# A new merge order for the step threads of a decoder block on eight cores

## The chip, the cores and the metric

The kernel runs on the 8 cores of one Trainium2 chip. The cores exchange nothing: each computes its own 2,048 tokens. The metric is the device time of one execution, in microseconds, of the slowest core, as the median of several runs.

## The reference, cut to what matters

```python
x = x + 0.5 * swiglu(rmsnorm(x, ffn1_norm), w_gate1, w_up1, w_down1)
h = rmsnorm(x, mix_norm)
glu_a, glu_b, q, k, v, g_conv, g_attn = jnp.split(h @ w_in, bounds, axis=-1)
u = causal_depthwise_conv(glu_a * sigmoid(glu_b), dw_w, dw_b)        # width 31
conv_out = silu(layernorm(u, ln_g, ln_b)) @ w_proj
attn_out = sliding_window_gqa_sinks(rope(q), rope(k), v, sinks) @ w_o  # window 128
merged = sigmoid(g_conv + gb_conv) * conv_out + sigmoid(g_attn + gb_attn) * attn_out
x = x + merged @ w_out
x = x + 0.5 * swiglu(rmsnorm(x, ffn2_norm), w_gate2, w_up2, w_down2)
return rmsnorm(x, final_norm)
```

D is 1024, the SwiGLU width is 2816 (22 chunks of 128), there are 16 query heads and 4 key/value heads of 64, and x is 2 x 8192 x 1024 float32.

## The kernel before, in words

A core holds its tokens with channels on the 128 partitions, as four tiles of 512 tokens (0 to 3) and a halo of 128 tokens ahead of them (H, written -1). Weights stream through eight SBUF slots `ws`: from the float32 inputs `wall` and `wd` by GpSimd's DMA queue when a block is first used, and from bf16 copies `wac` and `wdc` by SyncE's queue afterwards.

All work is cut into 807 steps, and each engine's program is one loop over the same list of steps (`for st in steps`), in which it emits its own part of each step. So the list sets the program order of all five engines at once, and an engine that waits in one step holds up everything behind it in its own queue. The steps that the text names are:

- `gu f t b`: gate and up products of FFN f, tile t, chunk b (16 matmuls, L607); ScalarE takes the activation and VectorE multiplies. `dn f t dc`: the down product (22 matmuls, L642); VectorE adds it to X (L962), ScalarE squares (L767), GpSimd sums the squares (L1113).
- `n1 t`: the sum of squares ahead of FFN 1, as 8 matmuls against ones (L618) on squares that ScalarE makes in `n1s t` (L792); `n1x` scales. `n3`, `n4` and their `n3x`, `n4x` are the norms ahead of FFN 2 and at the end, each one L626 product, two table loads and two functions on ScalarE, and L936 or L943 on VectorE.
- `glu t cc`: the two halves of a GLU chunk (16 matmuls). `uin` loads windows of it for the convolution, `conv t cc` convolves (32 matmuls, L681); VectorE takes it out of PSUM (L1014) and GpSimd sums it and its square.
- `at t k`: step k of the attention of a tile, pipelined over 16 units of four heads. It transposes probabilities made some steps earlier (L692, on even k; it needs GpSimd's `Pr`, L1160), computes the scores of unit k (L705) and the output product (L718, on odd k; it needs VectorE's masked copy `PT`, L1050, of the transposes one step earlier).
- `lns`, `lnb`, `lna i`: the layer norm behind the convolution, passed between VectorE (L1070, L1074), GpSimd (L1167) and ScalarE. `gin`, `gout`, `wo`: the gates and the output projections.

`Threads` writes eleven sequences of steps, one to a letter: F, H and G are FFN work (H and G are FFN 1 of the halo and of tile 1), N, P and O the norms, X loads, M the mixer's projections, C the convolution, A the attention, T the rotary tables. The string `ORDER` merges them: a letter takes the next step of its thread, and a number ahead of it takes so many. Within a thread the order is fixed. `Plan` then hands out PSUM banks, temporary tiles and weight slots in the order of the merged list, so that a moved step can take another bank or slot, and a weight's DMA is issued at the step behind the last use of its slot's former block.

Of the kernel before, what the change touches and what calls it, by code (L numbers as in the profile page):

```python
# [110 lines left out]


ORDER = """
6N3X3F6NF3HNH3NF2NHF2G2HGF4GHGFGXF2HFHG2FG2FGHG2HFH2XHF4G2H4F2HT3G2FH2G2H2FGH4TG4TN3T2HT2F6TG2FTNGHGF2NG2HG2NF
HG2MF3MF4M2F5MF7MF2MF2MAFMA2FACMA2CF3MA2CM2C2M2A2M2CAM2CMCAF2CFACA2FCAX3FCA2C2FCAC2F2CA2FAMA3CMACFACA6MT5M6TM
2T10MF4M4PTM3FMF4M2F5MF3MA2CMA2MA2FA3CACMCA2M3A6CAFCFAC2FAC2F2CA2FAFCFAXC2FACFA4FA5C3FCFCAFAM2FMFMOM4OTXT2M2T
2M2TNT3M4N2TN5MFMT7M2FM3F5M2F6MF3M2F2MAMA2CFA2MACMA3CFA2CA2M3CAMFA3CFAFAFCFAXC2F2CA2FAPC2FCAC2FAPCF2P2CA2C2FCF
2M2A2FACFMF2M3TF3M4T4M3T4MF8M2F4MFMFM2F9M2F3MCA2FAMAFCFCAC3MCA2CAMAM3CAF2CA2FA2CAPC3FACAFCA3CF2PFCPA2C2FAC4FA
2CM2FA3OFMC2OACFA14M2F7MFM3FM15F4P3F2O5F2O18FO9FO2F2O3F7O
"""  # L120


# [1257 lines left out]
```

## Time and profile before

| | us |
|---|---|
| median of 3 runs (1654.49 to 1657.05) | 1655.36 |
| profiled execution, span of the slowest core (core 0) | 1656.0 |
| spans of the eight cores | 1645.2 to 1656.0 |
| TensorE busy on core 0 | 1595.9 |
| VectorE, ScalarE, GpSimd busy | 761.7, 556.0, 481.1 |

The profiled execution has no device time of its own beside its span. The span lies 0.6 us over the median of the runs and inside their extent, so that what lies around the span is small here.

### The profile page before, as it was taken

The page shows a single profiled execution, that of the slowest core. Times are in us where ns is not written, and L with a number is a line of the kernel's source. Part 1 is how long each engine was busy: PE and PEld are TensorE (multiplying, and loading weights), DVE is VectorE, ACT ScalarE, POOL GpSimd, SP SyncE. Part 2 cuts the span into 40 slices and gives each one's busy share as a digit, 9 for nine tenths or more (in the row PEclk, how much of TensorE's full clock was granted, in tenths as well). Part 3 has the DMA queues.
Part 4 walks back from the last instruction along what each step waited for, and adds up shares of the span by engine and source line. Part 5 has one row for each costly group of instructions (what it writes and reads, how often), then busy time and mean ns, then how long its engine had stood idle before and what let it go on. Part 6 is the DMA issues. An engine that isn't in the chain of part 4 may idle for free.

```text
span 1656.0 us, 28011 instructions; the slowest of 8 cores (1645.2 to 1656.0 us)
## 1 busy us (share of the span) xinstructions
PE 1595.9 (96%) x9238; PEld 749.7 (45%) x9238; DVE 761.7 (46%) x1277; ACT 556.0 (34%) x1277; POOL 481.1 (29%) x542
## 2 busy tenths in 40 slices
PE   5999999999999998999999999999998999999997
PEld 2545555544444443444444444444443444444445
DVE  2322233455773446674444676632447673213222
ACT  4311122433441424353434344413333352221212
POOL 0111123233352343534131243413315541202002
PEclk9999999999999999999999999999999999999999
DMA  8999779889578579896753673556579776435647
GB/s 196 208 211 175 142 130 173 205 192 237 174 179 200 180 194 216 191 195 130 247 186 130 198 205 108 178 169 174 161 210 235 147 248 194 151 124 173 197 125 244
DMA packets 114748, 303.56 MB, mean 183 GB/s; under 512 B 14320, under 2 KB 38128, under 8 KB 114416
## 3 DMA queue, kind: packets, MB, share of 16 engines
q1 hardware_dynamic: 94496, 234.41, 45.3%
q0 software_dynamic: 19392, 66.27, 26.4%
q8 instruction: 79, 1.29, 0.3%
q10 hardware_dynamic: 720, 1.09, 0.2%
q14 instruction: 61, 0.50, 0.1%
HBM read 307.09 MB, written 67.17 MB: 226 GB/s over the span
## 4 chain that ended last, share of the span: by engine, by line
PE 83%; DMA 6%; DVE 4%; issue 3%; POOL 2%; ACT 1%; SPq 0%; DVEq 0%; ACTq 0%; POOLq 0%
PE ps L607 57%; PE ps L642 15%; PE ps L741 3%; PE ps L681 2%; DMA wac<-ws 2%; PE psb L607 2%; DMA ush<-uT 1%; PE psb L705 1%; DMA S<-xT 1%; PE ps L692 1%; PE ps L718 1%; DMA ws<-wdc 1%; DVE xnF L936 1%; POOL acc L1113 1%; DVE cq L1070 1%
## 5 line engine op out<-in xcount | busy, mean ns | idle before, releaser
L607 PE MATMUL ps<-xnF,ws 128*128 128x512 bf16 x2464 | 550.3, 381 | 6.9 <-DMA ws<-wall 4.1
L607 PEld LDWEIGHTS ps<-xnF,ws 128*128 128x128 bf16 x2464 | 238.4, 98 | 304.2 <-issue 29.8
L607 PE MATMUL ps<-xnM,ws 128*128 128x512 bf16 x1568 | 354.6, 380 | 0.1
L642 PE MATMUL ps<-Hb,ws 128*128 128x512 bf16 (+2 forms) x1408 | 275.4, 355 | 5.5 <-DMA ws<-wdc 2.6
L607 PEld LDWEIGHTS ps<-xnM,ws 128*128 128x128 bf16 x1568 | 151.6, 98 | 183.2 <-issue 7.8
L811 ACT ACTIVATE tm<-ps 128x512 f32<-128x512 f32 (+1 forms) x198 | 109.9, 558 | 368.4 <-PE ps L607 362.7
L642 PEld LDWEIGHTS ps<-Hb,ws 128*128 128x128 bf16 x1408 | 130.4, 98 | 145.5 <-issue 14.7
L950 DVE TENSOR_TENSOR Hb<-tm,ps 128x512 bf16<-128x512 f32 x96 | 65.8, 687 | 222.4 <-PE ps L607 207.0
L1113 POOL TENSOR_TENSOR acc<-acc,tm 128x512 f32<-128x512 f32 (+2 forms) x63 | 75.3, 1196 | 303.2 <-ACT tm L767 294.1
L607 PE MATMUL ps<-cq,ws 128*128 128x512 bf16 (+2 forms) x992 | 143.0, 298 | 0.0
L767 ACT ACTIVATE tm<-X 128x512 f32<-128x512 f32 (+2 forms) x91 | 54.1, 596 | 212.8 <-DVE X L962 180.5
L962 DVE SCALAR_TENSOR_TENSOR X<-ps,X 128x512 f32<-128x512 f32 (+2 forms) x72 | 44.9, 629 | 160.5 <-PE ps L642 160.4
L607 PEld LDWEIGHTS ps<-cq,ws 128*128 128x128 bf16 x992 | 75.2, 98 | 66.7 <-issue 3.6
L1160 POOL TENSOR_TENSOR Pr<-S,sm 128x512 bf16<-128x512 f32 x64 | 67.1, 1048 | 129.4 <-DVE sm L1022 129.4
L871 ACT ACTIVATE S<-S,sm 128x129 f32<-128x129 f32 x256 | 99.2, 391 | 12.8 <-DVE sm L1042 12.6
L1098 POOL DMA_DIRECT2D ws<-wall x77 | 43.1, 561 | 206.9 <-PE ps L607 134.2
L1081 DVE SCALAR_TENSOR_TENSOR tm<-tm,ps 128x512 f32<-128x512 f32 x64 | 43.7, 687 | 120.9 <-PE ps L607 120.9
L1172 POOL TENSOR_TENSOR cq<-tm 128x512 bf16<-128x512 f32 x32 | 41.1, 1284 | 188.1 <-DVE tm L1081 188.1
L896 ACT ACTIVATE tm<-ps,hcols_sb 128x512 f32<-128x512 f32 x64 | 43.3, 685 | 126.5 <-PE ps L607 125.8
L681 PE MATMUL ps<-RR,ws 128*32 128x512 bf16 x1024 | 62.8, 391 | 1.4 <-DMA RR<-ush 0.9
L1040 DVE TENSOR_REDUCE sm<-S 128x4 f32<-128x516 f32 x64 | 44.2, 691 | 40.9 <-POOL S L1154 33.1
L1167 POOL TENSOR_TENSOR cq<-cq,lnA 128x512 f32<-128x512 f32 x32 | 49.1, 1536 | 45.3 <-DVE cq L1070 41.4
(162 smaller groups left out, 1543.6 us busy)
## 6 DMA issues: line engine op xcount, KB each, us to landing
ws<-wac SPq DMA_DIRECT2D x225, 512.0 KB, 4.6
ws<-wall POOLq DMA_DIRECT2D x77, 512.0 KB, 9.8
wac<-ws SPq DMA_DIRECT2D x70, 512.0 KB, 7.9
ws<-wdc SPq DMA_DIRECT2D x80, 352.0 KB, 3.6
RR<-ush SPq DMA_DIRECT2D x128, 135.0 KB, 5.5
ws<-wd POOLq DMA_DIRECT2D x48, 352.0 KB, 7.7
wdc<-ws SPq DMA_DIRECT2D x32, 352.0 KB, 8.2
X<-xT SPq DMA_DIRECT2D x28, 256.0 KB, 9.8
```

Source lines behind the costliest of these rows:

```text
L607: m = mul(p[:, 0:N], lhsT=w[:, c, sub * 128:sub * 128 + 128], rhs=rhs[:, c, 0:N], start=c == 0, stop=c == 7)
L642: m = mul(p[:, 0:N], lhsT=w[:, j, :], rhs=h[:, fc, lo:hi], start=fc == 0, stop=fc == NFC - 1)
L681: m = mul(p[32 * g:32 * g + 32, :], lhsT=w[:, cc % 2, g, 32 * j:32 * j + 32], rhs=RR[:, cc % NRR, g, 4 * j:4 * j + NT], start=j == 0, stop ...
L741: m = mul(p[:, :], lhsT=w[:, c, dc % 2 * 128:dc % 2 * 128 + 128], rhs=merged(c), start=c == 0, stop=c == 7)
L767: f_(out=out[:, 0:N], in_=src, func=AF.Square).then_inc(sq.h, sq.mark(*name))
L811: f_(out=out[:, 0:N], in_=bank("g", f, t, b)[:, 0:N], func=func, scale=scale).then_inc(th.h, th.mark(f, t, b))
L871: f_(out=S[:, u % 3, h, 0:129], in_=S[:, u % 3, h, 0:129], func=AF.Exp, scale=0.125, bias=sm[:, u % 4, 1, h:h + 1], accum_out=sm[:, u % 4, ...
L950: tt(out=h_of(f, t)[:, b, 0:N], in0=y[:, 0:N], in1=bank("u", f, t, b)[:, 0:N], op=ALU.mult).then_inc(hk.h, hk.mark(f, t, b))
L962: stt(out=x, in0=bank("dn", f, t, dc)[:, 0:N], scalar=0.5, in1=x, op0=ALU.mult, op1=ALU.add).then_inc(xk.h, xk.mark("dn", f, t, dc))
L1113: tt(out=a[:, 0:N], in0=a[:, 0:N], in1=tile("sq", *st)[:, 0:N], op=ALU.add).then_inc(ak.h, ak.mark(*st))
L1160: tt(out=Pr[:, u % 4, :, :], in0=S[:, u % 3, :, 0:128], in1=sm[:, u % 4, 3, :].rearrange("p (h k) -> p h k", k=1).to_broadcast([128, 4, 128]),
L1167: tt(out=y, in0=y, in1=lnA[:], op=ALU.add).then_inc(lz.h, lz.mark(t, cc))
```

## The change

Only the string `ORDER` is replaced. The threads, the steps and the instructions of a step stay, so each engine does the same work in another order; banks, temporary tiles and weight slots follow. The string differs in many characters because the new one also spells some merges anew; two lines of it as they were and as they are:

```diff
 ORDER = """
-6N3X3F6NF3HNH3NF2NHF2G2HGF4GHGFGXF2HFHG2FG2FGHG2HFH2XHF4G2H4F2HT3G2FH2G2H2FGH4TG4TN3T2HT2F6TG2FTNGHGF2NG2HG2NF
+5NXN2X2F6NF3HNHNF2NF2NHF2G2HGF4GHGFGXF2HFHG2FG2FGHG5HF2XF4GH4F2HT3G2FH2G2H2FGH4TG4TN3T2HT2F6TG2FTNGHGF2NG2HG2N
...
-2CM2FA3OFMC2OACFA14M2F7MFM3FM15F4P3F2O5F2O18FO9FO2F2O3F7O
+AC4FA2CM2FA3OFMC2OACFA14M2F7MFM2FM14FPFPF2P3F2O5F2O16FO13FO2F2OF7O
 """
```

In steps, the moves that the prediction speaks of are these.

- Start: `n1s H` and `n1 H` (and `n1x H`) stand one `gu` earlier, behind `gu 0 0 1` and not behind `gu 0 0 2`.
- Tile 0, convolution stage: `glu H 6` goes ahead of `at 0 5`; `conv 0 4` goes two steps back.
- Tile 0, gates: `at 0 17` goes ahead of `lna 0 5` to `lna 0 7` and `gin 0 1`; `at 0 18` ahead of `lna 0 8`, `lna 0 9` and `dn 0 2 2`.
- Tile 1, convolution stage: `at 1 6` goes ahead of `glu 1 7`; `gu 1 0 5` and `at 1 9` go ahead of `conv 1 3`; `conv 1 5` goes behind `at 1 10`.
- Tile 3, convolution stage: `at 3 4` and `conv 3 1` go ahead of `glu 3 5`; `conv 3 3` behind `gu 1 1 18`; `conv 3 4` behind `gu 1 1 21` and `at 3 9`; `dn 1 1 0` comes right behind `conv 3 6`, and `at 3 11` between `dn 1 1 0` and `dn 1 1 1`. Behind `lns 3`, `n3x 1 2` and `n3x 2 2` go ahead of `lna 3 0` and `lna 3 1`.
- End: `n4 3` goes from behind `dn 1 4 2` to behind `dn 1 4 4`, `n4x 0 3` and `n4x 1 3` to behind `dn 1 4 6`.
- Elsewhere: three `gu` of the halo ahead of `gu 0 0 14`; `gu 1 0 1` two `q` steps back; `n3 1`, `n3 2` with `n2 3`, and `n3 3` one `gu` earlier; some `n3x` and `n4x` a step or two earlier.

TensorE's rows at the very start; `xnF` is the normed input of tile 0, `cq` here that of the halo, `xnM` that of tile 1, and rows with `ones_sb` are the `n1` sums.

```order
 L618 MATMUL ps<-xnF,ones_sb 128x512 x8
-L607 MATMUL ps<-xnF,ws 128x512 x48
+L607 MATMUL ps<-xnF,ws 128x512 x32
 L618 MATMUL ps<-cq,ones_sb 128x128 x8
 L607 MATMUL ps<-xnF,ws 128x512 x16
 L607 MATMUL ps<-cq,ws 128x128 x64
 L618 MATMUL ps<-xnM,ones_sb 128x512 x8
-L607 MATMUL ps<-xnF,ws 128x512 x16
+L607 MATMUL ps<-xnF,ws 128x512 x32
```

Sixteen products of tile 0 have moved from ahead of the halo's sum to behind that of tile 1.

TensorE's rows at the gates of tile 0; L692 is the transpose of `at 0 16` and `at 0 18`, L718 the output product of `at 0 17` and `at 0 19`, L607 a `gin`, L642 `dn 0 2 2`.

```order
 L692 MATMUL ps<-ident_sb,Pr 128x128 x8
-L607 MATMUL ps<-xnM,ws 128x512 x16
-L718 MATMUL ps<-PT,V 64x256 x8
-L642 MATMUL ps<-Hb,ws 128x512 x22
-L692 MATMUL ps<-ident_sb,Pr 128x128 x8
+L718 MATMUL ps<-PT,V 64x256 x8
+L607 MATMUL ps<-xnM,ws 128x512 x16
+L692 MATMUL ps<-ident_sb,Pr 128x128 x8
+L642 MATMUL ps<-Hb,ws 128x512 x22
```

The first L718 now stands right behind the transpose, and the second transpose ahead of the down product.

TensorE's rows in the convolution stage of tile 3, from `gu 1 1 19` to `conv 3 7`, before:

```order
L607 MATMUL ps<-xnF,ws 128x512 x32
L705 MATMUL psb<-kT,cq 128x256 x4
L718 MATMUL ps<-PT,V 64x256 x8
L681 MATMUL ps<-RR,ws 32x512 x32
L692 MATMUL ps<-ident_sb,Pr 128x128 x8
L705 MATMUL psb<-kT,cq 128x256 x4
L681 MATMUL ps<-RR,ws 32x512 x32
L607 MATMUL ps<-xnF,ws 128x512 x16
L642 MATMUL ps<-Hb,ws 128x512 x44
L705 MATMUL psb<-kT,cq 128x256 x4
L718 MATMUL ps<-PT,V 64x256 x8
L681 MATMUL ps<-RR,ws 32x512 x32
```

The same stretch in the changed kernel:

```order
L607 MATMUL ps<-xnF,ws 128x512 x48
L705 MATMUL psb<-kT,cq 128x256 x4
L718 MATMUL ps<-PT,V 64x256 x8
L681 MATMUL ps<-RR,ws 32x512 x32
L692 MATMUL ps<-ident_sb,Pr 128x128 x8
L705 MATMUL psb<-kT,cq 128x256 x4
L681 MATMUL ps<-RR,ws 32x512 x64
L642 MATMUL ps<-Hb,ws 128x512 x22
L705 MATMUL psb<-kT,cq 128x256 x4
L718 MATMUL ps<-PT,V 64x256 x8
L642 MATMUL ps<-Hb,ws 128x512 x22
L681 MATMUL ps<-RR,ws 32x512 x32
```

All three FFN chunks now stand ahead of the attention step, and a down product (22 of L642) stands between the last attention output and `conv 3 7`.

## Rows read from the trace of the kernel before

**Rows 1.** The page: the span, and each engine's busy time.

```profile
span 1656.0 us, 28011 instructions; the slowest of 8 cores (1645.2 to 1656.0 us)
...
PE 1595.9 (96%) x9238; PEld 749.7 (45%) x9238; DVE 761.7 (46%) x1277; ACT 556.0 (34%) x1277; POOL 481.1 (29%) x542
```

**Rows 2.** TensorE's timeline at the start: start, duration, instruction, idle before.

```profile
18.64 13.08 PE L607 MATMUL ps<-xnF,ws 128*128 128x512 bf16 x48 [4.08 <-DMA ws<-wall]
34.72 1.66 PE L618 MATMUL ps<-cq,ones_sb 128*128 128x128 bf16 x8 [3.00 <-ACT cq L792]
```

**Rows 3.** ScalarE's timeline at the start.

```profile
34.27 1.71 ACT L792 ACTIVATE cq<-S 128x128 bf16<-128x128 f32 x8 [3.58 <-DMA S<-xT]
```

**Rows 4.** TensorE's timeline, tile 0, `at 0 6`.

```profile
391.03 0.61 PE L692 MATMUL ps<-ident_sb,Pr 128*128 128x128 bf16 x8 [2.11 <-POOL Pr L1160]
```

**Rows 5.** TensorE's timeline, tile 0, `gin 0 1` to `at 0 19`.

```profile
475.15 3.62 PE L607 MATMUL ps<-xnM,ws 128*128 128x512 bf16 x16
...
485.19 0.61 PE L692 MATMUL ps<-ident_sb,Pr 128*128 128x128 bf16 x8 [1.01 <-POOL Pr L1160]
487.34 0.63 PE L718 MATMUL ps<-PT,V 128*64 128x256 bf16 x8 [1.54 <-DVE PT L1050]
```

**Rows 6.** VectorE's timeline there: the masked copies in `at 0 16`.

```profile
475.43 1.29 DVE L1050 TENSOR_TENSOR PT<-ps,masks_sb 128x1024 bf16<-128x1024 bf16 x2
```

**Rows 7.** TensorE's timeline, tile 1, `at 1 6` to `at 1 8`, then `gu 1 0 6`.

```profile
656.61 0.39 PE L705 MATMUL psb<-kT,cq 64*128 64x256 bf16 x4
658.84 0.39 PE L705 MATMUL psb<-kT,cq 64*128 64x256 bf16 x4 [1.84 <-DVE S L1036]
661.17 0.63 PE L718 MATMUL ps<-PT,V 128*64 128x256 bf16 x8 [1.93 <-DVE PT L1050]
662.44 1.01 PE L692 MATMUL ps<-ident_sb,Pr 128*128 128x128 bf16 x8 [0.64 <-POOL Pr L1160]
...
679.78 1.89 PE L607 MATMUL ps<-xnF,ws 128*128 128x512 bf16 x8 [1.40 <-DVE tm L953]
```

**Rows 8.** VectorE's timeline there: `at 1 6` from reciprocal to masked copies.

```profile
657.08 0.17 DVE L1022 RECIPROCAL sm<-sm 128x4 f32<-128x4 f32 x1
...
659.74 1.28 DVE L1050 TENSOR_TENSOR PT<-ps,masks_sb 128x1024 bf16<-128x1024 bf16 x2
```

**Rows 9.** GpSimd's timeline there: the probabilities that `at 1 6` transposes.

```profile
652.10 1.05 POOL L1160 TENSOR_TENSOR Pr<-S,sm 128x512 bf16<-128x512 f32 x1
```

**Rows 10.** TensorE's timeline, convolution stage of tile 3, rows with a wait.

```profile
1246.95 0.63 PE L718 MATMUL ps<-PT,V 128*64 128x256 bf16 x8 [1.93 <-DVE PT L1050]
...
1279.22 0.61 PE L692 MATMUL ps<-ident_sb,Pr 128*128 128x128 bf16 x8 [2.70 <-POOL Pr L1160]
...
1292.39 5.14 PE L642 MATMUL ps<-Hb,ws 128*128 128x512 bf16 x23 [0.67 <-DVE Hb L956]
...
1302.92 0.61 PE L692 MATMUL ps<-ident_sb,Pr 128*128 128x128 bf16 x8 [2.66 <-POOL Pr L1160]
```

**Rows 11.** TensorE's waits on core 5, 1220 to 1303 us: total, times, longest.

```profile
PE ps L692 <- POOL Pr L1160: 4.2, 3, 2.7
PE ps L642 <- DVE Hb L956: 2.3, 1, 2.3
PE ps L718 <- DVE PT L1050: 1.9, 1, 1.9
```

**Rows 12.** Stretches of core 0: length, each engine's busy time, granted clock, DMA.

```profile
662.10:665.50 3.40, 3.06 (x28) 1.54 (x32) 3.02 (x7) 1.65 (x8) 1.32 (x3) 0.50 1.04 215
...
1279.90:1283.30 3.40, 3.40 (x36) 1.12 (x32) 2.00 (x4) 2.17 (x9) 2.66 (x3) 0.50 1.09 240
1303.80:1307.20 3.40, 3.40 (x11) 1.20 (x10) 1.73 (x4) 2.17 (x9) 2.87 (x3) 0.50 1.01 231
```

**Rows 13.** The same view, from `glu 3 5` to `lns 3`.

```profile
1238.37:1310.20 71.83, 63.48 (x511) 28.15 (x510) 44.27 (x82) 23.37 (x88) 37.12 (x47) 0.95 0.93 213
```

**Rows 14.** VectorE's timeline at the end: `n4x 0 3` and `n4x 1 3`.

```profile
1642.47 2.40 DVE L943 SCALAR_TENSOR_TENSOR X<-X,cols_sb,acc 128x384 f32<-128x384 f32 x4
```

More of the change, by code:

```diff
@@ L113 @@
 ORDER = """
-6N3X3F6NF3HNH3NF2NHF2G2HGF4GHGFGXF2HFHG2FG2FGHG2HFH2XHF4G2H4F2HT3G2FH2G2H2FGH4TG4TN3T2HT2F6TG2FTNGHGF2NG2HG2NF
[L115 to L118, printed above, removed]
-2CM2FA3OFMC2OACFA14M2F7MFM3FM15F4P3F2O5F2O18FO9FO2F2O3F7O
+5NXN2X2F6NF3HNHNF2NF2NHF2G2HGF4GHGFGXF2HFHG2FG2FGHG5HF2XF4GH4F2HT3G2FH2G2H2FGH4TG4TN3T2HT2F6TG2FTNGHGF2NG2HG2N
+FHG2MF3MF4M2F5MF7MF2MF2MAFMA2FACMA2CF3MA2CM2C3M2AM2CAMCMCAF3CFACA2FCAX3FCA2C2FCAC2F2CA2FAM2A3CMA2CFA6MT5M6TM2T
+10MF3MPM3PTM3FMF4MF2MF3MF3MA2CMA2MA2FA3CA2CMAMAM2A2CFA4CFA2C2FAC2F2CA2FAFCFAXC2FACFA4FA5C3FCFCAFAM2FMFMOM4OTXT
+2M2T2M2TNT3M4N2TN5MFMT7MFM4F5M2F6MF3M2F2MAMA2CFA2MACMA3CFA2CA2M3CAMFA3CFAFAFCFAXC2F2CA2FAPC2FCAC2FAPCF2P2CA2C2
+FCF2M2A2FACFMF2M3TF3M4T4M3T4MF8MF4M2FMFM2F9M2F3MCA2FAMAFCFCAC2MCACMAMCAM2CAF2CA3FACA2CPCFAFCAFCACF2P2CFCPA2C2F
+AC4FA2CM2FA3OFMC2OACFA14M2F7MFM2FM14FPFPF2P3F2O5F2O16FO13FO2F2OF7O
 """
```

## The prediction, made before the run

> **What bounds the kernel now.** I read the page first, then the waits, then TensorE's timeline over the whole span. The page says that TensorE is busy for 1595.9 of 1656.0 us and every other engine for less than half [rows 1]. All steps stay, so what a new order can win lies in the 60.1 us in which TensorE does nothing and in the time that it runs at half clock. The first 19 us are start-up, which no moved step touches. The idle time of the rest is a short list of waits at fixed places. [rows 2 to 11] hold those that the change comes near: the halo's sum at the start, the attention steps of tiles 0, 1 and 3 in their convolution stages, and a down product behind them. Core 5, at the low end of the spans, has the same waits in tile 3: 8.4 us against 8.0 us of core 0's rows, so they belong to the order and not to one core [rows 10, 11].
>
> A wait costs more than its length. Behind the clusters of waits the granted clock falls to 0.50, that is 1.2 of 2.4 GHz, for 3.4 us [rows 12]. With TensorE busy throughout, half of such a stretch is lost: 1.7 us each time. The Trainium skill ("TensorE: Matmul & The Clock Gate", "What's actually happening") says that the array is throttled by default and that activity releases it. The rows agree, since each half-clock stretch follows idle time. [...]
>
> **The change part by part.** A minus is time won. Sixteen matmuls of one half of a gin take about 3.5 us with their neighbours overlapping [rows 5].
>
> *Start, +3.5.* The halo's sum waits 3.00 us for ScalarE's squares [rows 2], and those wait for the halo's x to land at 34.27 us [rows 3]. SyncE issues that DMA when the first weight block has landed, which no step moves. So the sum still begins at 34.7 us, but with 16 products fewer ahead of it: the wait grows to about 6.5 us, and the products are done later, with nothing to hide them. The half clock behind this wait I leave as it is. Bounds: +2 if weight DMAs behind it had made TensorE wait anyway, and +5.2 if one more stretch at half clock comes (+1.7).
>
> *Tile 0, at 0 6, -0.4.* The transpose waits 2.11 us for GpSimd's probabilities [rows 4]. `glu H 6`, about 0.4 us of short products, now runs ahead of it, while the probabilities come when they did. Bounds: 0, and -2.1.
>
> *Tile 0, gates, -1.0.* Two waits are removed: 1.01 and 1.54 us [rows 5]. The second transpose now has `at 0 17`, its reciprocal and its probabilities ahead of the layer norm steps, and the last output product has a whole down product to cover it. But the first output product moves to right behind its transpose, at 475.15 us, and needs masked copies that end at 475.43 + 1.29 = 476.72 [rows 6]. That is a new wait of 1.6 us that `gin 0 1` had hidden: -2.55 + 1.57 = -1.0. Bounds: 0, and -2.6.
>
> *Tile 1, three attention steps in a row, -1.5.* They wait 1.84 + 1.93 + 0.64 = 4.41 us [rows 7]. The new order puts `glu 1 7` between the first and the second. Then the first transpose comes 3.5 us earlier, at 652.6, and waits for probabilities that end at 653.15: 0.5 [rows 9]. VectorE takes 661.02 - 657.08 = 3.9 us from the reciprocal to the end of the copies [rows 8]. It is free from about 654.8 (this I read between its rows), so they end at 658.7, where TensorE arrives at 657.9: 0.8. The next transpose waits for one `glu` result, the reciprocal and GpSimd's product (1.05, [rows 9]) behind that: about 1.6. Together 2.9, so -1.5. Bounds: +0.5, and -4.4.
>
> *Tile 1, gu 1 0 6, -1.4.* It waits 1.40 us for VectorE [rows 7], which sat behind GpSimd's sums for three convolutions in a row. With `gu 1 0 5` and `at 1 9` between them the sums have 4 us more. Bounds: 0, and -1.4.
>
> *Tile 3, -8.0.* This is the largest term: 1.93 + 2.70 + 0.67 + 2.66 = 7.96 us [rows 10]. (a) 1.93: the output product of `at 3 5` waited for copies with only `conv 3 1` between; now `glu 3 5` (3.5 us) lies there too. (b) 2.70: `at 3 10` had only `conv 3 5` behind `at 3 9`, while VectorE still held the results of two gate chunks, each two operations. These now have `gu 1 1 21` behind them, and their remainder is done before `at 3 9`. (c) 0.67: `dn 1 1 0` needed the last gate chunk, which stood right ahead of it. Now two attention steps and three convolutions lie between. (d) 2.66: `at 3 12` had only `conv 3 7` behind `at 3 11`; now `dn 1 1 1`, about 4.7 us, lies between too. I followed VectorE and GpSimd from `at 3 4` to `lns 3` in the new order with these durations and found each result ready at least 0.5 us before TensorE comes. Bounds: -2 if most of it comes back behind `lns 3`, and -8.4.
>
> *End, +1.2.* TensorE waits there for weight DMAs, so moving `n4 3` back wins nothing. ScalarE's block of table loads and two functions now begins behind `dn 1 4 4`. So `n4x 0 3` and `n4x 1 3`, 2.40 us of VectorE, come behind `dn 1 4 6` and end later than `dn 1 4 7` does [rows 14]. The last addition to X, the last square, the last sum and the final norm queue behind them: about 1.2 us on the end. Bounds: 0, and +2.4.
>
> *Elsewhere, 0.* The three halo chunks ahead of `gu 0 0 14` use weights that landed long before. `n3 1`, `n3 2` and `n3 3` move one `gu` forward; GpSimd's last sum ends about 0.25 us before they need it. If that cover fails, each costs a few tenths.
>
> Waits: 3.5 - 0.4 - 1.0 - 1.5 - 1.4 - 8.0 + 1.2 = -7.6.
>
> *Clock, -5.1.* Core 0 has two half-clock stretches in tile 3, at 1279.9 and 1303.8, and one in tile 1, at 662.1 [rows 12]. The two go with their waits: -3.4. In tile 1 the wait is shorter but not gone, and core 0 has another such stretch behind the gates of tile 0. I count one of these two: -1.7.
>
> Sum against the profiled execution: 1656.0 - 7.6 - 5.1 = 1643.3. Against the median of 1655.36 it is 1642.7. The time is that of the slowest of eight cores, and which one that is changes with the half-clock stretches, so I round up: 1643.
>
> **The rivals.**
>
> *The time comes back, 1651.* Behind `lns 3` VectorE carries the layer norm, `n3x` and the down products' results with hardly a gap. If it enters that stage later relative to TensorE than before, new waits stand there. Half of tile 3's and tile 1's terms would be lost (+5.4), and two half-clock stretches would stay (+3.4): 1642.7 + 8.8 = 1651.5. For it speaks that the new order queues four `n3x` operations ahead of the layer norm's first. Against it: the entry, `lns 3`, follows the same steps in both orders, and TensorE waits for nothing in the rows there.
>
> *VectorE and GpSimd are the bound, 1660, slower.* In this case the waits belong to a chain that must run its length: probabilities, copies, sums. They then reappear at the next consumer, all gains are 0, and the start and the end cost 3.5 + 1.2: 1655.4 + 4.7 = 1660. It decides if one of the two engines has no room in tile 3's stretch. They are busy for 44.27 and 37.12 of 71.83 us, and the new order leaves 71.8 - 8.0 - 3.4 = 60.4 [rows 13]. At 73% this is unlikely.
>
> *All half-clock stretches behind attention go, 1639.* In tile 1, tile 0's gates and `at 0 6` two more would go: 1642.7 - 3.4 = 1639.
>
> **How the numbers follow.** A measurement of this kernel can tell about 0.2%, 3.3 us, from no change. Chances: the forecast 0.70, with a range of its own of 1638 to 1648; time that comes back 0.15; the two engines as the bound 0.05; all stretches gone 0.10. Four in ten of the case that comes back lie within 3.3 us of before, and so do four in ten of the bound case. So faster 0.89, no change 0.08, slower 0.03. The range for 8 in 10 takes in the forecast, the low case and the better half of what comes back: 1637 to 1651.
>
> **What would show it.** In the changed kernel's trace: the halo's sum still begins near 34.7 us, with some 6.5 us idle ahead of it. The waits of 1.93, 2.70, 0.67 and 2.66 us in tile 3 are gone, and no wait over 1 us stands between `at 3 4` and `lns 3`. A new wait of about 1.6 us for the masked copies stands at `at 0 17`. Tile 1 still has waits of 2.9 us in its three attention steps. The last TensorE product comes over 1 us later behind `dn 1 4 7`. What would make it wrong: half-clock stretches that stay although their waits are gone, and new waits behind `lns 3`.

## The result, and the profile after

The changed kernel takes 1650.23 us (median of 6 runs) against 1655.88 us (median of 6) of the kernel before beside it. Two of its six runs, in which one die of four cores was granted a lower clock, are left out of the ratio, and the median of the other four is 1649.4 us; all medians, means and differences from here on are of such undisturbed runs alone. The ratio is 0.9959, with a 95% interval of 0.9946 to 0.9972: faster by 0.4%, or 6.4 us between the medians. The forecast was 12.7 us. The time lies inside the forecast range of 1637 to 1651, near its upper end, where the rival "the time comes back" had put it (1651). A later comparison gave 0.9963 (e5 below). The expectations of the experiments still count from 1650.2.

The page of the profile after, of core 5, its slowest. The two lines answer to [rows 1].

```profile
span 1648.4 us, 28012 instructions; the slowest of 8 cores (1638.2 to 1648.4 us)
...
PE 1589.0 (96%) x9238; PEld 748.9 (45%) x9238; DVE 761.6 (46%) x1277; ACT 556.1 (34%) x1277; POOL 482.4 (29%) x542
```

TensorE's timeline of the same core: the rows with a wait, at the places of [rows 2, 4, 5, 7, 10]. The columns are start, duration, instruction, and in brackets the idle time before it with what ended it.

```profile
35.26 1.66 PE L618 MATMUL ps<-cq,ones_sb 128*128 128x128 bf16 x8 [7.65 <-ACT cq L792]
...
392.81 0.61 PE L692 MATMUL ps<-ident_sb,Pr 128*128 128x128 bf16 x8 [2.12 <-POOL Pr L1160]
...
482.36 0.84 PE L718 MATMUL ps<-PT,V 128*64 128x256 bf16 x8 [1.54 <-DVE PT L1050]
...
657.54 0.61 PE L692 MATMUL ps<-ident_sb,Pr 128*128 128x128 bf16 x8 [0.48 <-POOL Pr L1160]
662.98 0.63 PE L718 MATMUL ps<-PT,V 128*64 128x256 bf16 x8 [0.63 <-DVE PT L1050]
664.85 0.61 PE L692 MATMUL ps<-ident_sb,Pr 128*128 128x128 bf16 x8 [1.24 <-POOL Pr L1160]
...
1274.47 0.61 PE L692 MATMUL ps<-ident_sb,Pr 128*128 128x128 bf16 x8 [1.47 <-POOL Pr L1160]
1297.46 1.10 PE L724 MATMUL ps<-lnA,onesf_sb 128*128 128x512 f32 x2 [0.33 <-POOL lnB L1144]
1300.41 0.63 PE L718 MATMUL ps<-PT,V 128*64 128x256 bf16 x8 [0.68 <-DVE PT L1050]
1323.40 0.63 PE L718 MATMUL ps<-PT,V 128*64 128x256 bf16 x8 [1.93 <-DVE PT L1050]
...
1640.79 0.77 PE L626 MATMUL ps<-acc,onesf_sb 128*128 128x128 f32 x2 [2.82 <-POOL acc L1113]
```

Most of the forecast's signs are there. The halo's sum begins at 35.26 us behind a longer wait; the new wait of 1.54 us stands at `at 0 17`; tile 1 keeps 2.35 us. Of tile 3's four waits three are gone. The fourth, at `at 3 10` (1274.47), is 1.47 us here, and 0 to 4.20 us over the cores, where the forecast had no wait over 1 us. The three rows ahead of the last are `lns 3`, `at 3 13` and `at 3 15`, at the end of the convolution stage and behind it, where the forecast had nothing.

To see where the time went, I measured each stage as the time between the starts of two TensorE steps, and took the mean over the six cores whose record is complete, before and after:

| stage | before | after | change | forecast |
|---|---|---|---|---|
| start to `gu 0 1 0` | 56.8 | 60.4 | +3.6 | +3.5 |
| `glu 0 5` to `gu 0 2 12` (`at 0 6`) | 28.9 | 30.2 | +1.4 | -0.4 |
| `at 0 15` to `n3 0` (gates of tile 0) | 87.0 | 86.4 | -0.7 | -1.0 |
| `glu 1 5` to `gu 1 0 7` | 39.5 | 34.8 | -4.7 | -2.9, and half of -1.7 of clock |
| `glu 3 3` to `lns 3` | 76.8 | 69.6 | -7.2 | -8.0, and -3.4 of clock |
| `lns 3` to `gu 1 2 2` | 37.1 | 39.5 | +2.4 | 0 |
| `dn 1 4 0` to the end | 24.1 | 25.1 | +1.1 | +1.2 |

So most of the miss lies in tile 3: -11.4 us forecast, -4.8 measured. The other rows are less sure, as each kernel has one execution here, and its cores differ by up to 6 us in the `at 0 6` row. The experiments take tile 3 apart.

### The profile page after: what moved, and what is told of

The parts are those of the page before. It is cut to its first block, busy times and chain, and to the rows that moved or that the text cites. A ratio compares the mean times of both kernels' runs of the same rounds, so it can differ in the third digit from the quotient of the medians.

```text
span 1648.4 us, 28012 instructions; the slowest of 8 cores (1638.2 to 1648.4 us)
## 1 busy us (share of the span) xinstructions
PE 1589.0 (96%) x9238; PEld 748.9 (45%) x9238; DVE 761.6 (46%) x1277; ACT 556.1 (34%) x1277; POOL 482.4 (29%) x542
## 4 chain that ended last, share of the span: by engine, by line
PE 84%; DMA 6%; DVE 4%; issue 3%; POOL 1%; ACT 1%; SPq 1%; DVEq 0%; ACTq 0%; POOLq 0%
PE ps L607 57%; PE ps L642 15%; PE ps L741 3%; PE ps L681 2%; PE psb L607 2%; DMA ush<-uT 1%; DMA wac<-ws 1%; DMA S<-xT 1%; PE psb L705 1%; PE ps L718 1%; SPq L1230 1%; PE ps L692 1%; DVE xnF L936 1%; DMA X<-xT 1%; DMA RR<-ush 1%
## 5 line engine op out<-in xcount | busy, mean ns | idle before, releaser
L607 PE MATMUL ps<-xnF,ws 128*128 128x512 bf16 x2464 | 548.7, 381 | 5.4 <-DMA ws<-wall 4.3
L607 PEld LDWEIGHTS ps<-xnF,ws 128*128 128x128 bf16 x2464 | 238.3, 98 | 302.0 <-issue 26.6
L607 PE MATMUL ps<-xnM,ws 128*128 128x512 bf16 x1568 | 356.4, 381 | 0.1
L642 PE MATMUL ps<-Hb,ws 128*128 128x512 bf16 (+2 forms) x1408 | 273.0, 355 | 4.6 <-DMA ws<-wdc 2.7
L607 PEld LDWEIGHTS ps<-xnM,ws 128*128 128x128 bf16 x1568 | 151.7, 98 | 185.1 <-issue 10.8
L642 PEld LDWEIGHTS ps<-Hb,ws 128*128 128x128 bf16 x1408 | 130.9, 99 | 141.1 <-issue 8.8
L607 PE MATMUL ps<-cq,ws 128*128 128x512 bf16 (+2 forms) x992 | 141.2, 296 | 0.0
L1098 POOL DMA_DIRECT2D ws<-wall x77 | 43.2, 562 | 222.6 <-PE ps L607 129.8
L607 PEld LDWEIGHTS ps<-cq,ws 128*128 128x128 bf16 x992 | 74.8, 98 | 65.2 <-issue 1.0
L1172 POOL TENSOR_TENSOR cq<-tm 128x512 bf16<-128x512 f32 x32 | 41.1, 1284 | 183.5 <-DVE tm L1081 183.5
L681 PE MATMUL ps<-RR,ws 128*32 128x512 bf16 x1024 | 60.7, 382 | 2.8 <-DMA RR<-ush 2.7
L1167 POOL TENSOR_TENSOR cq<-cq,lnA 128x512 f32<-128x512 f32 x32 | 50.1, 1567 | 43.1 <-DVE cq L1070 39.1
L1040 DVE TENSOR_REDUCE sm<-S 128x4 f32<-128x516 f32 x64 | 44.2, 691 | 37.3 <-POOL S L1154 29.8
```

The costliest lines, as they stand in the source:

```text
L607: m = mul(p[:, 0:N], lhsT=w[:, c, sub * 128:sub * 128 + 128], rhs=rhs[:, c, 0:N], start=c == 0, stop=c == 7)
L642: m = mul(p[:, 0:N], lhsT=w[:, j, :], rhs=h[:, fc, lo:hi], start=fc == 0, stop=fc == NFC - 1)
L681: m = mul(p[32 * g:32 * g + 32, :], lhsT=w[:, cc % 2, g, 32 * j:32 * j + 32], rhs=RR[:, cc % NRR, g, 4 * j:4 * j + NT], start=j == 0, stop ...
L1167: tt(out=y, in0=y, in1=lnA[:], op=ALU.add).then_inc(lz.h, lz.mark(t, cc))
```

## The experiments

All are reorderings of the same steps, or an edit of `kept_at`, but for e12. Diffs of the order are written in steps. e1 to e4, e5 to e8, e9 to e11 and e12 ran in four sets, each set on a chip of its own beside the kernel before. The kernel before took 1655.6, 1654.7, 1656.3 and 1657.4 us in the four sets, so times are best compared within a set. Times are medians; "to before" is the ratio with its 95% interval. "Tile 3" is the time from `glu 3 3` to `gu 1 2 2`, mean over the cores: 113.9 us in the kernel before, 109.1 in the changed one.

| | median | to before | tile 3 |
|---|---|---|---|
| e1, start put back | 1646.5 | 0.9947 [0.9934, 0.9960] | 108.4 |
| e2, old order with tile 3's moves | 1648.5 | 0.9968 [0.9941, 0.9995] | 107.5 |
| e3, new order, A75 and A77 copied in tile 0 | 1647.9 | 0.9955 [0.9939, 0.9970] | 107.8 |
| e4, old order, the same | 1655.1 | 0.9998 [0.9988, 1.0008] | 114.0 |
| e5, changed kernel again | 1648.6 | 0.9963 [0.9950, 0.9976] | 108.2 |
| e6, start, end and copies | 1646.0 | 0.9943 [0.9931, 0.9955] | 107.7 |
| e7, e6 with `at 3 15` later | 1644.3 | 0.9940 [0.9928, 0.9952] | 107.1 |
| e8, e6 with D22 to D28 copied in tile 0 | 1640.8 | 0.9932 [0.9906, 0.9958] | 104.4 |
| e9, e8 with `n3x 1 2` earlier | 1645.5 | 0.9931 [0.9914, 0.9948] | 105.0 |
| e10, e9 with `at 0 6` put back | 1646.2 | 0.9931 [0.9911, 0.9951] | 105.0 |
| e11, old order, e8's copies | 1655.3 | 0.9991 [0.9978, 1.0004] | 111.3 |
| e12, e9 with short additions | 1643.5 | 0.9906 [0.9880, 0.9932] | 102.7 |

### The start

> The new order, with the start alone put back: gu 0 0 2 again ahead of the halo's norm and gu 0 0 3 ahead of tile 1's. Theory (the halo's sum waits for x, which lands at 34.3 us whatever stands ahead of it): the wait ahead of it falls from 7.65 us to about 3, the stage from the first product to gu 0 1 0 takes 56.8 us again instead of 60.4, and all of the 3.6 us reach the end: about 1646.6 against 1650.2, ratio to the old order 0.9943. Rival (a later stage that is fed by weight DMAs takes it back): the start is 3.6 us shorter, but the time stays within 1 us of 1650.

```diff
-5NXN2X2F6NF3HNHNF2NF2NHF2G2HGF4GH...
+6N3X3F6NF3HNH3NF2NHF2G2HGF4GH...
```

The stage from `gu 0 0 0` to `gu 0 1 0` is 39.1 us, as in the kernel before (39.2), and 41.6 in the changed one. On core 6, the slowest here, the halo's sum waits 2.90 us. From the program's start to `gu 0 1 0` it takes 56.3 to 57.3 us (means over the cores) in the eleven kernels here that have the old start, and 59.4 to 60.7 in the three with the new one: 3.5 us between their means. In the whole time it is less sure. The medians differ by 2.9 us, the mean over all eight cores by 3.5 (1639.8 and 1643.2), the ratios by 0.0012, some 2 us, with intervals that overlap. So most of the start's time reaches the end.

### Tile 3's moves alone

> The old order, with only the moves in tile 3's convolution stage up to lns 3 (n3x 1 2 and n3x 2 2 stay behind lna 3 0 and lna 3 1). Theory: the stage from glu 3 3 to lns 3 falls by about 7 us, as in the new order, and some of it is given back behind lns 3 through GpSimd, which is late there: 1655.9 - 7.2 + 1 = 1649.7. My prediction's price for this part was 8.0 of waits and 3.4 of clock: 1644.5. Rival (the loss behind lns 3 comes from n3x ahead of the layer norm alone, and not from the shorter stage): nothing is given back, 1648.7, and at 3 15 waits for its masked copies no longer than in the old order (0.95 us at most, not 1.93).

```diff
...
-glu 3 5; uin 3 3; at 3 4; conv 3 1; uin 3 4; at 3 5; glu 3 6
+uin 3 3; at 3 4; conv 3 1; glu 3 5; at 3 5; glu 3 6; uin 3 4
...
```

The stage up to `lns 3` falls by 8.2 us, and 1.7 us come back behind it. `n3x 1 2` and `n3x 2 2` stand behind `lna 3 1` here, as in the old order, and `at 3 15` still waits 1.65 us on every core, against 1.93 in the changed kernel and 0 to 0.95 in the old. So of my rival's "four `n3x` ahead of the layer norm" only 0.3 us of the wait is due to them, and 0.6 in the mean of the stage (38.9 against 39.5). The rest comes with the shorter stage.

### What holds at 3 10

The wait of 2.70 us [rows 10] is put down to GpSimd's `Pr`. What GpSimd itself waited for stands in its own timeline. Core 0 of the kernel before:

```profile
1276.76 1.12 POOL L1098 DMA_DIRECT2D ws<-wd  x2 [4.51 <-PE ps L681]
...
1278.02 1.05 POOL L1160 TENSOR_TENSOR Pr<-S,sm 128x512 bf16<-128x512 f32 x1
```

The same place on core 5 of the changed kernel:

```profile
1270.15 0.59 POOL L1098 DMA_DIRECT2D ws<-wd  x1 [5.60 <-DMA wac<-ws]
1270.99 0.53 POOL L1098 DMA_DIRECT2D ws<-wd  x1 [0.24 <-issue]
1272.61 0.53 POOL L1098 DMA_DIRECT2D ws<-wd  x1 [1.10 <-DMA wac<-ws]
1273.13 0.20 POOL L1154 COPY S<-sink_sb 128x4 f32<-128x4 f32 x1
1273.28 1.04 POOL L1160 TENSOR_TENSOR Pr<-S,sm 128x512 bf16<-128x512 f32 x1
```

And the chain of that core there: start, length, what.

```profile
1258.63 13.44 DMA wac<-ws
1272.11 0.49 issue
1272.61 0.10 POOL ws L1098
```

GpSimd fetches down blocks (L1098) into slots that gate blocks held. It may do so only when the write-out of the old block to its bf16 copy `wac` is complete, and that DMA took 13.44 us. `Pr` is queued behind the fetch. The name in the first fence, `<-PE ps L681`, misled me: TensorE had long been done. The chain of core 0 in the kernel before names the write-out there too:

```profile
1266.17 10.06 DMA wac<-ws
1276.23 0.02 issue
1276.26 0.02 POOLq L333
1276.27 0.47 issue
...
1276.76 0.49 POOL ws L1098
```

Two kernels test it, one on each order:

```diff
 def kept_at(key):
-    return 1 if second_ffn(key) and (key[0] == "D" or key[1] % 2) else 0
+    return 1 if second_ffn(key) and (key[0] == "D" or key[1] % 2) and key not in (("A", 75), ("A", 77)) else 0
```

> The new order; the bf16 copies of the gate and up blocks A75 and A77 are written in tile 0 and not in tile 1, so that tile 1 reads the copies. Theory A: GpSimd's weight fetch for the down blocks D19 and D21 is held by the write-out of A75 and A77 from the same slots, and the probabilities for at 3 10 are queued behind it. Then this fetch waits for no write-out, at 3 10's wait (0.9 to 4.2 us on six of eight cores) is under 0.4 us on all, and the time falls by 1.5 to 3 us against the new order's 1650.2, to about 1648. Theory B, my prediction's: VectorE is late with the gate chunks there. Then the wait stays and the time is 1650.

> The old order with the same edit (A75 and A77 are copied in tile 0) and nothing else. Theory A: the 2.70 us wait of at 3 10 on core 0 was the write-out of A75, landed at 1276.23; it goes without any step being moved, with the half clock behind it: 1655.9 - 2.7 - 1.7 = 1651.5, or 1653 if the clock stays. Theory B (VectorE holds the results of two gate chunks, as my prediction has it): the wait stays at about 2.7 us and the time at 1655.9.

Core 0 of e3, whose first wait over 0.25 us in the stage is now at `lns 3`:

```profile
1295.50 1.10 PE L724 MATMUL ps<-lnA,onesf_sb 128*128 128x512 f32 x2 [1.28 <-POOL lnB L1144]
1298.47 0.63 PE L718 MATMUL ps<-PT,V 128*64 128x256 bf16 x8 [0.69 <-DVE PT L1050]
1321.26 0.85 PE L718 MATMUL ps<-PT,V 128*64 128x256 bf16 x8 [1.86 <-DVE PT L1050]
```

Core 0 of e4:

```profile
1275.79 0.61 PE L692 MATMUL ps<-ident_sb,Pr 128*128 128x128 bf16 x8 [1.23 <-POOL Pr L1160]
1288.98 5.14 PE L642 MATMUL ps<-Hb,ws 128*128 128x512 bf16 x23 [2.33 <-DVE Hb L956]
1299.52 0.61 PE L692 MATMUL ps<-ident_sb,Pr 128*128 128x128 bf16 x8 [2.67 <-POOL Pr L1160]
```

In the new order theory A holds: `at 3 10` waits on none of the six complete cores. The gain in the stage is smaller than expected, 1.2 us on the mean of the cores, since the wait at `lns 3` grows from 0.48 us on their mean to 1.28 on all. In the old order neither theory holds. The wait of 2.70 us becomes 1.23, and that of `dn 1 1 0` grows from 0.67 to 2.33: together 3.56 us, where there were 3.37. Cores 3, 5, 6 and 7 of the kernel before had just this pair, 1.24 and 2.33. So two causes lay over each other: VectorE's backlog, which the forecast named and which the new order removes, and under it a write-out whose landing differs from core to core, which the new order keeps. Neither edit alone shows the other.

### Are the parts independent, and what holds the steps behind lns 3

> The changed kernel unaltered, as the control for the three beside it. Every theory: 1650.2 within 1.5 us, at 3 10 waiting 0 to 4 us with a different length on each core, and 3.3 us more than the old order up to gu 0 1 0.

> The new order with its start and its end put back (n4 3 behind dn 1 4 2, n4x 0 3 and n4x 1 3 ahead of dn 1 4 5), and A75 and A77 copied in tile 0. Theory: the parts are independent, 3.3 for the start, 1.0 for the end and 1.2 for the write-outs in tile 3: 1650.2 - 5.5 = 1644.7. Rival (the end is bound by the weight DMAs of the last down products, and putting the norm back wins nothing there): 1645.7, with the stage from dn 1 4 0 to the end at 25 us and not at 24.

```diff
...
-dn 1 4 3; dn 1 4 4; n4 3; dn 1 4 5; dn 1 4 6; n4x 0 3; n4x 1 3
+n4 3; dn 1 4 3; dn 1 4 4; n4x 0 3; n4x 1 3; dn 1 4 5; dn 1 4 6
```

e5 came at 1648.6 us. e6 is 2.7 us below it in the medians and 4.0 in the mean over all eight cores (1638.4 and 1642.4), where 5.5 was expected. The intervals of the two ratios overlap, so the whole time does not show that the parts add up. By stages they are there: the start at 38.8 us (41.3 in e5), the end at 24.2 (25.0), with the last norm's wait at 1.91 us again and not 2.8.

> The kernel before it in this list, with at 3 15 moved behind dn 1 1 7. Theory: behind lns 3 VectorE is late by a fixed amount, since two n3x operations of 1.8 us each stand ahead of the scores and the masked copies, and one down product more is enough cover: the 1.9 us wait goes, with the half clock that follows it on some cores, and no new one stands up to gu 1 2 2: 2 to 2.5 us less. Rival (VectorE is full there, so the wait moves): another wait of 1.5 to 2 us appears at at 3 16, at dn 1 1 7 or at a later product, and the time stays within 0.5 us.

```diff
-dn 1 1 6; at 3 15; lna 3 5; dn 1 1 7
+dn 1 1 6; lna 3 5; dn 1 1 7; at 3 15
```

TensorE's rows with a wait behind `at 3 13`, core 0 of e6:

```profile
1320.96 0.63 PE L718 MATMUL ps<-PT,V 128*64 128x256 bf16 x8 [1.85 <-DVE PT L1050]
1332.33 1.89 PE L607 MATMUL ps<-xnF,ws 128*128 128x512 bf16 x8 [0.71 <-DVE X L962]
```

The same on core 0 of e7:

```profile
1322.82 3.61 PE L607 MATMUL ps<-xnF,ws 128*128 128x512 bf16 x16 [2.51 <-DVE tm L953]
```

The wait moved, as the rival said: 1.85 + 0.71 = 2.56 us became 2.51 at `gu 1 2 2`. One product more of cover does not shorten VectorE's chain from `lns 3` to there. The two medians differ by 1.7 us, but tile 3 only by 0.5; the rest lies in stages that are equal in both kernels, and I don't count it.

> The kernel with start, end and write-outs put right, and in addition the down blocks D22 to D28 copied in tile 0, so that tile 1 reads them in bf16 through SyncE's queue and GpSimd issues seven fetches fewer between at 3 10 and dn 1 1 4. Theory: lns 3 waits 1.28 us for GpSimd's sum and at 3 13 waits 0.68 us behind GpSimd's sink column because GpSimd issues fetches of some 0.57 us between them; both waits fall under 0.3 us, and the stage from glu 3 3 to dn 1 1 3 is 1.5 us shorter; at 3 15 keeps its 1.9 us. Rival (GpSimd is late because ScalarE's squares come late, not for its fetches): both waits stay. The seven extra write-outs in the down stage of tile 0 may cost up to 2 us there, so the whole may be 1 us either way of the kernel without them.

```diff
-    return 1 if second_ffn(key) and (key[0] == "D" or key[1] % 2) and key not in (("A", 75), ("A", 77)) else 0
+    return 1 if second_ffn(key) and (key[0] == "D" and not 22 <= key[1] <= 28 or key[0] == "A" and key[1] % 2) and key not in (("A", 75), ("A", 77)) else 0
```

Both waits are gone on all six complete cores, and `at 3 15` waits 1.22 us. From `glu 3 3` to `dn 1 1 3` it takes 69.35 us against 71.92, 2.6 less, and tile 3 is 3.3 us shorter, on every complete core of both dies. (The medians differ by 5.2 us, more than this stage explains; I don't count the rest.) So GpSimd's weight fetches, with what they wait for, were what held `lns 3` and `at 3 13`.

> The kernel with start and end put back and with A75, A77 and D22 to D28 copied in tile 0; now n3x 1 2 also goes from behind dn 1 1 3 to behind dn 1 1 0, that is from behind lns 3 to ahead of it. Theory: from lns 3 to gu 1 2 1 VectorE is the bound, and ahead of lns 3 it has room (36 of 52 us). So 1.5 to 3.5 us of L936 leave the full stretch: at 3 15's wait of 1.2 us and the 0.7 us ahead of gu 1 2 1 go, none over 0.5 us appears ahead of lns 3, and the stretch from glu 3 3 to gu 1 2 2 falls by 1.9 us from 104.4. Rival (the room ahead of lns 3 is used up by the shorter stage): a wait of 1 us or more appears at at 3 12, at lns 3 or at at 3 13 and the stretch keeps its length within 0.5 us.

```diff
-dn 1 1 0; at 3 11; ... dn 1 1 3; n3x 1 2; n3x 2 2; lna 3 0
+dn 1 1 0; n3x 1 2; at 3 11; ... dn 1 1 3; n3x 2 2; lna 3 0
```

This theory fell. Two L936 left the stretch, no wait over 0.25 us came ahead of `lns 3`, and still `at 3 15` waits 1.28 us and `gu 1 2 1` 0.70; tile 3 is 0.7 us longer. VectorE's rows in core 1 of e9 show why:

```profile
1303.97 0.68 DVE L962 SCALAR_TENSOR_TENSOR X<-ps,X 128x512 f32<-128x512 f32 x1
1304.58 3.08 DVE L1070 TENSOR_TENSOR cq<-cq,lnB 128x512 f32<-128x512 f32 x1
1307.61 0.69 DVE L1074 SCALAR_TENSOR_TENSOR cq<-tm,cq 128x512 bf16<-128x512 f32 x1
1308.22 3.50 DVE L936 SCALAR_TENSOR_TENSOR xnF<-X,cols_sb,accM 128x512 bf16<-128x512 f32 x2
```

GpSimd's rows at the same time:

```profile
1304.58 2.51 POOL L1167 TENSOR_TENSOR cq<-cq,lnA 128x512 f32<-128x512 f32 x2
1308.22 1.27 POOL L1113 TENSOR_TENSOR acc<-acc,tm 128x512 f32<-128x512 f32 x1 [1.13 <-ACT tm L767]
1309.45 1.72 POOL L1167 TENSOR_TENSOR cq<-cq,lnA 128x512 f32<-128x512 f32 x1
```

L1070 takes 0.68 us where GpSimd does nothing beside it. Here it starts together with two additions on GpSimd, which end at 1307.09, and itself ends at 1307.66, 0.57 us behind them: it ran behind both. The Trainium skill ("SBUF — State Buffer", "SBUF: two separate sides") calls the port pair that VectorE and GpSimd share an exclusive lock: of a VectorE operation with two inputs in SBUF, such as L1070, and a GpSimd operation that reads SBUF, the one that starts first has the pair for the whole instruction, and the other blocks. The trace agrees that VectorE was blocked, with 3.08 us for an operation of 0.68. The last kernel tests it by its consequence. In tile 3 it leaves out the addition of the layer norm's offset for 448 of 512 columns:

> The kernel with n3x 1 2 ahead of lns 3, where GpSimd's addition in lna 3 0 to 3 7 (L1167) now covers only 64 of 512 columns in tile 3; the other columns stay without the layer norm's offset, so this part of the computation is left out. Theory: behind lns 3 VectorE is held by GpSimd and not only by its own work. L1070 takes 0.68 us alone and 1.75 and 3.08 us beside L1113 and L1167, and two L936 take 1.82 and 1.76 where others take 0.74. With the additions short, at 3 15's wait of 1.28 us and the 0.71 us in gu 1 2 1 go, and the stretch from lns 3 to gu 1 2 2 falls by 1.5 to 2 us from 38.0. Rival (VectorE's own operations fill the stretch): both waits stay within 0.3 us.

```diff
-                    tt(out=y, in0=y, in1=lnA[:], op=ALU.add).then_inc(lz.h, lz.mark(t, cc))
+                    m = 64 if t == 3 else NT
+                    tt(out=y[:, 0:m], in0=y[:, 0:m], in1=lnA[:, 0:m], op=ALU.add).then_inc(lz.h, lz.mark(t, cc))
```

VectorE's rows of e12, core 1, at the place of those above:

```profile
1311.78 0.68 DVE L1070 TENSOR_TENSOR cq<-cq,lnB 128x512 f32<-128x512 f32 x1
1314.37 0.69 DVE L1074 SCALAR_TENSOR_TENSOR cq<-tm,cq 128x512 bf16<-128x512 f32 x1 [1.91 <-ACT tm L890]
1314.98 2.55 DVE L936 SCALAR_TENSOR_TENSOR xnF<-X,cols_sb,accM 128x512 bf16<-128x512 f32 x2
```

This L1070 is back at 0.68 us, the two L936 take 2.55 us and not 3.50, both waits of TensorE are gone on all six complete cores, and `lns 3` to `gu 1 2 2` takes 35.7 us against 38.0. VectorE did the same operations in both kernels. A rival would be that the short additions help by ending the layer norm's chain sooner, and not by freeing VectorE. It does not hold here: in e9 VectorE never waits over 0.17 us between 1298.5 and 1316 us, so only shorter operations of its own could bring `at 3 15`'s masked copies forward, and in e12 VectorE even waits 1.91 us for ScalarE. So in this order the two engines together bind the stretch. In the changed kernel itself this is argued and not tested: there VectorE also waits 1.37 and 1.19 us for ScalarE behind `lns 3`. Its busy times fit, core 5, ahead of `lns 3` (at 1297.46), behind it up to `gu 1 2 2`, and in the densest part of that (columns as in [rows 12]):

```profile
1257.00:1297.00 40.00, 38.53 (x335) 17.36 (x334) 27.33 (x49) 13.70 (x50) 24.74 (x30) 1.00 0.93 212
1297.00:1337.00 40.00, 36.14 (x184) 16.04 (x184) 31.81 (x49) 20.84 (x49) 25.39 (x26) 1.00 0.85 224
1309.00:1332.00 23.00, 21.02 (x114) 9.65 (x113) 19.45 (x26) 11.85 (x29) 16.65 (x15) 1.00 0.76 211
```

VectorE is at 68% ahead of `lns 3`, at 80% behind it and at 85% in the 23 us, where VectorE with GpSimd adds up to 36.1 us. These busy times already contain the blocking.

### The old order with all the copies, and at 0 6

> The old order, nothing moved, with A75, A77 and D22 to D28 copied in tile 0. Theory: in the old order the waits of tile 3 (1.93, 2.70 or 1.24, 0.67 or 2.33, 2.67) come from the distance between a transpose, the scores ahead of it and VectorE's queue, and the write-outs and fetches add little: the stretch from glu 3 3 to lns 3 falls by 1 us at most from 76.8, so the new order is needed for its gain. Rival (GpSimd's fetches were the cause all along, and the merge only moved them): at 3 12's wait of 2.67 us goes too, the stretch is under 74 us and the time 1652.

Tile 3 up to `lns 3` takes 74.7 us, 2.1 less than before and 8 more than e8: between what the two theories said. The wait of `at 3 12` falls from 2.67 to 1.55 us, so 1.1 us of it was GpSimd's fetches, which the forecast had not seen. The other waits stay (1.93, 1.24, 2.33), and the whole time is that of before. The new order is needed for the gain.

> The kernel before it in this list, with glu H 6 behind at 0 6 again as in the old order. Theory: at 0 6 waits for probabilities that are queued in GpSimd behind a weight fetch, which waits for the write-out of its slot's former block; glu H 6 ahead of it covers nothing, since SyncE's write-out is issued behind the reloads of the same stage whatever TensorE does. The stage from glu 0 5 to gu 0 2 12, which took 28.5 to 30.3 us in the kernels with the new order and 28.9 to 29.0 in those with the old, is 28.5 to 29.5 us, that is 0 to 1 us shorter than beside it, and the whole time is within 1 us. Rival, my prediction's (glu H 6 gives 0.4 us of cover): the stage is 0.4 us longer than beside it.

The stage takes 29.7 us against 29.8 in e9. The shortest wait of `at 0 6` over the cores is 1.47 us here and in e11, and 1.18 in e9: `glu H 6` covers 0.3 us, near the 0.4 of the forecast. But the waits reach 4.0 us with the new order and 3.8 with the old, on cores where a write-out lands late. The row of core 7 of the changed kernel, which waits 4.03 us, shows GpSimd's fetch ahead of `Pr`:

```profile
393.75 0.60 POOL L1098 DMA_DIRECT2D ws<-w  x1 [3.75 <-DMA wac<-ws]
```

Over all kernels the stage took 28.5 to 30.4 us with the new order there (mean 29.7) and 28.9 to 29.7 with the old (mean 29.2). So most of the +1.4 of the first table is scatter, and no gain from the move is seen in the stage.

## Why the prediction was half right

**Right: the signs and most small terms.** The start was +3.5 by forecast, +3.6 in the table, 3.5 between the kernels with either start, and 2 to 3.5 in the whole time when put back. Its size is in part luck. The halo's wait grew by 4.1 us on the mean of the cores (2.5 to 6.6) and not by 3.5. The half clock "I leave as it is" grew from 3.4 us on most cores to 6.8 or more on all, but on core 5 it began at 32.1 us, inside the wait, so that TensorE lost little by it. `at 0 17` waits 1.54 us (1.6 forecast), and the gates gave 0.7 in the table and 1.1 between the means of all kernels (1.0 forecast). The end cost 1.1 (1.2). Tile 1 gave 4.7 where 2.9 of waits and 0.9 of clock were expected. Its three attention waits are 2.35 us on all six complete cores, not 2.9, and the half-clock stretch there, which all eight cores had before, is left on two.

**Wrong: "tile 3, -8.0" for the waits.** (a), (c) and (d) went as priced. (b) did not. The step that failed is that VectorE's two gate chunks were the only cause of `at 3 10`'s wait. e4 shows that they were one of two; e3 shows that the other, the write-out ahead of GpSimd's fetch, is all that stays, 1.96 us on the mean of six cores. With 0.5 us at `lns 3`, the waits of the stage fell by 5.6 us. A sign of the two causes stood in [rows 10, 11]: core 5 did not have "the same waits" as core 0. The sums are alike, but `dn 1 1 0` waited 2.3 us there and 0.67 on core 0.

**Wrong: "elsewhere, 0" behind `lns 3`.** +2.4 us came back, 1.5 of waits and 0.9 of half clock. I had given this rival 0.15, with the right place and about the right time, but for the wrong reason: `n3x` ahead of the layer norm is worth 0.3 to 0.6 us (e2). VectorE and GpSimd have a joint backlog there (e12), which the shorter stage hands on to its successor. I had argued against it that TensorE waits for nothing there. That was misread: core 0 itself waited 0.71 us at `gu 1 2 1` (1344.67), as all six cores did, and four of the six also had 0.95 us at `at 3 15`. The cover was nearly used up.

**Wrong: "clock, -5.1".** This is the term most off. I counted core 0's stretches as if the order made them. But taking each core's waits off its stage from `glu 3 3` to `lns 3`, cores 0 and 1 of the kernel before keep 70.8 us, core 3 68.7, and cores 5, 6 and 7 67.4, the last three with the same kinds of wait and no stretch. The mean loss on these six was 1.3 us, not 3.4. The other two, cores 2 and 4, had two and three stretches; with them it is 2.1. And a new wait can make a new one. Core 2 of the changed kernel, behind the 1.93 us of `at 3 15`:

```profile
1314.90:1318.30 3.40, 3.40 (x10) 1.27 (x9) 3.40 (x6) 2.02 (x3) 2.51 (x2) 0.52 0.70 143
```

Five of the eight cores have such a stretch there, and three have the same wait without one. By stages (us from the start of the span, one execution of each kernel), the half-clock time of all eight cores, halved and taken as a mean over them, changed like this from the kernel before to the changed one:

| stage, us | before | after |
|---|---|---|
| start, 0 to 200 | 1.9 | 3.6 |
| `at 0 6`, 200 to 450 | 0.2 | 1.1 |
| gates of tile 0, 450 to 600 | 1.3 | 1.3 |
| tile 1, 600 to 720 | 1.9 | 0.4 |
| 720 to 1000 | 0.4 | 0 |
| tile 3 to `lns 3`, 1225 to 1310 | 2.1 | 0.2 |
| behind `lns 3`, 1310 to 1345 | 0 | 1.1 |
| end, from 1600 | 4.1 | 5.0 |

So the stretches of tiles 1 and 3 did go, and about as much came at other places, though in part where TensorE was idle. Over the whole span, (1 - granted clock) times span, mean over cores and runs, is 11.1 to 12.0 us in four sets of runs of the kernel before, and 11.4 and 11.1 us in the two sets of the changed one. Forecast: 5.1 less. In e6, where waits at the start and at `at 3 10` are gone too, it is 8.2, in e9 7.8.

So tile 3 gave -5.6 of waits, -1.6 of clock and of waits under 0.25 us together, and +2.4 behind it: -4.8 in all, for a forecast of -11.4.

## What to carry to other kernels

When an engine waits for a product of an in-order queue, look at what stands ahead of the product in that queue, a DMA issue too, and at which landing that issue needs; the releaser's name is not enough. Before a stage is shortened, look at how much cover the next stage has left, on all cores: waits of 0.71 and 0.95 us there say that it has none. A stretch of low clock seen on one core is priced with the share of cores that have it.

By the ratios the best order here is that of e8 or e9, 0.9932 and 0.9931, against 0.9959 for the change as made: start and end as before, tiles 1 and 3 as changed, and nine more blocks copied in tile 0. Their intervals overlap with those of e6 and e7; that they beat the changed kernel of e5 by more than chance is shown by tile 3's own time (104.4 and 105.0 us against 108.2, on every complete core), less by the medians.

## What the hardware showed that I had not expected

A write of one weight block from SBUF to memory took 10.06 and 13.44 us to land while the DMA engines were over 0.9 busy (the two chains above). Its landing time on the cores spread enough to make the wait behind it 0 to 4.2 us in one execution of one program.

An operation of VectorE of 0.68 us lasted 3.08 beside two of GpSimd.

The cores of one execution differ also where no step was moved. From `gu 1 0 7` to `gu 0 3 3` the complete cores of the kernel before take 183.3 to 187.1 us, and up to 187.8 in e9, on a core with 3.75 us of waits. The cause is in the rows. In the kernel before, the down product `dn 1 0 4` waits 0 to 2.13 us for a weight block. Core 0, then core 6:

```profile
767.00 6.59 PE L642 MATMUL ps<-Hb,ws 128*128 128x512 bf16 x22 [1.99 <-DMA ws<-wd]
760.29 4.91 PE L642 MATMUL ps<-Hb,ws 128*128 128x512 bf16 x22
```

On cores 0 and 7, with the longest of these waits (1.99 and 2.13 us), a half-clock stretch of 3.4 us follows, which costs 1.7 us more: 6.59 and not 4.91 us for the same products. On the others none does. With the waits and this cost taken off, all six keep 183.2 to 183.5 us. Why the block lands later on some cores stays open.
